# Output projection's last two weight blocks taken slice by slice, last down block in slices of 512, 320 and 192

## The diff under test

Blocks 2 and 3 of the output projection go slice by slice: after block 1 the order of (block, slice) is (2,0), (3,0), (2,1), (3,1), (2,2), (3,2). The sums and the scale of a slice are finished after its block 3 units, and the 16 products of that slice are put behind the units that follow, three to a unit instead of four. The earlier chunks' backlog of squares is taken slice by slice too. In the last down block the slices are 512, 320 and 192 tokens wide instead of 448, 384 and 192, with the buffers that follow from it.

```diff
-        SEG = [(0, 342), (342, 107), (449, 64), (513, 171), (684, 149), (833, 193)]
+        SEG = [(0, 342), (342, 171), (513, 171), (684, 149), (833, 193)]
...
-        backlog = [(dc, wi) for dc in range(4) for wi in range(3)]
         todo = []
         stq = []
-        for cbk, w, wkey in blocks:
+        backlog = [(dc, wi) for wi in range(3) for dc in range(4)]
+        bw = {cbk: (w, wkey) for cbk, w, wkey in blocks}
+        for cbk, wi in ((1, 0), (1, 1), (1, 2), (2, 0), (3, 0), (2, 1), (3, 1), (2, 2), (3, 2)):
+            w, wkey = bw[cbk]
+            c0, n = PW[wi]
             if cbk == 3:
-                for wi, (c0, n) in enumerate(PW):
-                    dve(lambda e, c0=c0, n=n: e.tensor_copy(accb[:, c0:c0 + n], acc[:, c0:c0 + n]),
-                        [("acc", wi)], [("accb", wi)])
-            for wi in range(3):
-                for dc in range(4 * cbk, 4 * cbk + 4):
-                    wout_unit(dc, wi, w, wkey)
-                    if cbk < 3:
-                        if backlog:
-                            stat_unit(*backlog.pop(0))
-                        stat_unit(dc, wi)
-                        continue
-                    if len(stq) > 1:
-                        stat_mm(*stq.pop(0))
+                dve(lambda e, c0=c0, n=n: e.tensor_copy(accb[:, c0:c0 + n], acc[:, c0:c0 + n]),
+                    [("acc", wi)], [("accb", wi)])
+            for dc in range(4 * cbk, 4 * cbk + 4):
+                wout_unit(dc, wi, w, wkey)
+                if len(stq) > (1 if cbk == 3 and dc > 12 else 0):
+                    stat_mm(*stq.pop(0))
+                if cbk < 3:
+                    if backlog:
+                        stat_unit(*backlog.pop(0))
+                    stat_unit(dc, wi)
+                else:
                     stat_sq(dc, wi)
                     stq.append((dc, wi))
-                    for fn_ in todo[:4]:
-                        fn_()
-                    del todo[:4]
-            if cbk == 1:
+                for fn_ in todo[:3]:
+                    fn_()
+                del todo[:3]
+            if (cbk, wi) == (1, 2):
                 u2T = A.alloc("u2T", R_A, 32 * UT, BF16, "p (k t) -> p k t", t=UT)
...
-            W = ((0, 448), (448, 384), (832, 192))
+            W = ((0, 512), (512, 320), (832, 192))
...
-                mm(ps(SB[0], 448), ones, accdb, True, True, [("ones", 0), ("accdb", 0)], [("ps", SB[0])])
+                mm(ps(SB[0], 512), ones, accdb, True, True, [("ones", 0), ("accdb", 0)], [("ps", SB[0])])
...
-                act(sqb[dc % 4], hT[:, dc, 1 + t0:1 + t0 + n], AF.Square, hk, [("sqb", dc % 4)])
+                act(sqb[dc % 4][:, 0:n], hT[:, dc, 1 + t0:1 + t0 + n], AF.Square, hk, [("sqb", dc % 4)])
```

More of the change, by code:

```diff
@@ L1226, in down_block @@
                 ws.append((si, slots[si][:, 0:2 * nch * 512].rearrange("p (q j c) -> p q j c", q=2, c=512)))
-            W = ((0, 448), (448, 384), (832, 192))
+            W = ((0, 512), (512, 320), (832, 192))
             o = R_A
-            sqd = [A.alloc("sqd", o + i * 1792, 1792, F32) for i in range(3)]; o += 5376
+            sqd = [A.alloc("sqd", o + i * 2048, 2048, F32) for i in range(3)]; o += 6144
             sqb = [A.alloc("sqb", o + i * 768, 768, BF16) for i in range(4)]; o += 3072
             hg = A.alloc("hg", o, 12288, F32, "p (k t) -> p k t", t=192); o += 12288
-            accd = A.alloc("accd", o, 1792, F32); o += 1792
-            accdb = A.alloc("accdb", o, 896, BF16); o += 896
-            rd = [A.alloc("rd", o + i * 1792, 1792, F32) for i in range(3)]; o += 5376
+            accd = A.alloc("accd", o, 2048, F32); o += 2048
+            accdb = A.alloc("accdb", o, 1024, BF16); o += 1024
+            rd = [A.alloc("rd", o + i * 2048, 2048, F32) for i in range(3)]; o += 6144
+            assert o <= R_A + 32 * UT
             preload(AF.Exp, 1)
```

## The program it belongs to

```python
h = h + jnp.einsum('bse,ed->bsd', mix, w_out[l])
u2 = rmsnorm(h, norm2_g[l])
up = jnp.einsum('bsd,df->bsf', u2, w_up[l])
up = depthwise_conv_centred(up, conv_w[l], conv_b[l])
gate, val = up[..., :D_FF], up[..., D_FF:]
h = h + jnp.einsum('bsf,fd->bsd', jax.nn.silu(gate) * val, w_down[l])
return rmsnorm(h, final_g)
```

## Where the time went without the edit

| | before |
|---|---|
| time, median of 3 | 1540.74 us (1540.3 to 1612.31) |
| the profiled execution: its time, the span of its slowest core | 1540.67 us, 1539.1 us |
| spans of the 8 cores | 1532.3 to 1539.1 us |
| granted TensorE clock, mean of a core | 0.985 to 0.988 |
| TensorE matmul, weight load busy | 95%, 57% of the span |
| VectorE, ScalarE, GpSimd busy | 46%, 30%, 5% of the span |
| chain that ended last | TensorE 88%, DMA 4%, VectorE 4%, issue 2%, ScalarE 1% |

### One profiled run, no edit

How to read it: one execution, slowest core, us unless ns; L and a number is a source line. 1 busy time by engine, 2 the same in 40 slices (tenths; PEclk the granted TensorE clock), 3 DMA queues, 4 the chain that set the end, 5 groups by cost and what they waited for, 6 DMA issues and landing times.

```text
span 1539.1 us, 25354 instructions; the slowest of 8 cores (1532.3 to 1539.1 us)
## 1 busy us (share of the span) xinstructions
PE 1460.5 (95%) x10115; PEld 884.7 (57%) x10115; DVE 707.4 (46%) x979; ACT 455.5 (30%) x795; POOL 69.7 (5%) x97
## 2 busy tenths in 40 slices
PE   5789899899879998999999999999999999999996
PEld 2344444567658665666654466664456665446655
DVE  2166377634455548444442244443234444223477
ACT  3256351377763222222210022220012222002244
POOL 1112110000000000000000000000000000000000
PEclk9899999999989999999999999999999999999999
DMA  9886314301407622253234442524444424255205
GB/s 217 155 192 170 79 32 91 56 1 38 102 1 189 114 56 55 56 101 65 55 69 82 93 86 55 97 42 82 75 90 77 89 42 83 53 100 108 56 13 207
DMA packets 44117, 131.74 MB, mean 86 GB/s; under 512 B 3809, under 2 KB 15074, under 8 KB 43874
## 3 DMA queue, kind: packets, MB, share of 16 engines
q0 software_dynamic: 23856, 90.44, 32.1%
q1 hardware_dynamic: 19858, 38.63, 7.8%
q10 hardware_dynamic: 288, 1.05, 0.4%
HBM read 212.16 MB, written 8.39 MB: 143 GB/s over the span
## 4 chain that ended last, share of the span: by engine, by line
PE 88%; DMA 4%; DVE 4%; issue 2%; ACT 1%; SPq 0%; DVEq 0%; ACTq 0%; POOL 0%; POOLq 0%
PE psum L213 87%; DMA arena<-xT_own 2%; DVE arena L235 2%; ACT arena L229 1%; DVE arena L241 1%; DMA arena<-xT_oth 1%; PE psum L217 1%; DMA arena<-rope 1%; DVE arena L907 0%; DVE arena L239 0%; DVE arena L257 0%; SPq L260 0%; DVE arena L252 0%; DVEq L1418 0%; DVEq L173 0%
## 5 line engine op out<-in xcount | busy, mean ns | idle before, releaser
L213 PE MATMUL psum<-arena 128*128 128x344 bf16 (+8 forms) x9881 | 1451.7, 307 | 67.2 <-ACT arena L229 19.9
L213 PEld LDWEIGHTS psum<-arena 128*128 128x128 bf16 x9881 | 869.3, 98 | 631.5 <-issue 97.0
L241 DVE SCALAR_TENSOR_TENSOR arena<-psum,arena 128x1026 f32<-128x1026 f32 (+1 forms) x208 | 248.8, 1203 | 352.1 <-ACT arena L229 331.8
L229 ACT ACTIVATE arena<-psum,arena 128x1026 f32<-128x1026 f32 (+6 forms) x127 | 130.0, 1026 | 761.0 <-PE psum L213 760.3
L235 DVE TENSOR_TENSOR arena<-psum,arena 128x512 f32<-128x512 f32 (+8 forms) x250 | 163.4, 658 | 284.9 <-PE psum L213 222.2
L229 ACT ACTIVATE arena<-arena 128x4 f32<-128x4 f32 (+11 forms) x284 | 156.8, 566 | 203.9 <-DVE arena L235 137.5
L229 ACT ACTIVATE arena<-psum 128x1024 bf16<-128x1024 f32 (+5 forms) x271 | 170.6, 665 | 108.7 <-PE psum L213 71.0
L235 DVE TENSOR_TENSOR arena<-arena 128x256 f32<-128x256 f32 (+10 forms) x265 | 168.7, 666 | 41.4 <-ACT arena L229 17.3
L245 DVE TENSOR_SCALAR arena<-arena 128x1024 bf16<-128x1024 f32 (+5 forms) x49 | 33.5, 705 | 69.1 <-DMA arena<-xT_own 38.6
L241 DVE SCALAR_TENSOR_TENSOR arena<-arena 128x342 bf16<-128x342 f32 (+4 forms) x100 | 55.5, 602 | 4.7 <-ACT arena L229 3.0
L260 POOL DMA_DIRECT2D arena<-wup x22 | 16.4, 743 | 561.3 <-PE psum L213 540.6
(11 more groups left out here) (22 smaller groups left out, 16.5 us busy)
## 6 DMA issues: line engine op xcount, KB each, us to landing
arena<-wup POOLq DMA_DIRECT2D x22, 2048.0 KB, 14.3
arena<-wdn POOLq DMA_DIRECT2D x12, 1536.0 KB, 10.6
arena<-xT_nat SPq DMA_DIRECT2D x16, 513.0 KB, 12.6
arena<-win POOLq DMA_DIRECT2D x4, 2048.0 KB, 26.3
arena<-xT_oth SPq DMA_DIRECT2D x16, 512.0 KB, 5.4
arena<-wout POOLq DMA_DIRECT2D x4, 2048.0 KB, 21.2
arena<-xT_own SPq DMA_DIRECT2D x14, 513.0 KB, 11.4
y<-arena SPq DMA_DIRECT2D x12, 384.0 KB, 3.0
```

Of the source, the lines that this page charges most:

```text
L213: return S_.op("pe", lambda e: e.matmul(out, lhsT, rhs, start=start, stop=stop, skip_group_check=skip), reads, writes)
L229: return S_.op("act", lambda e: e.activation(out, in_, func, **kw), reads, writes)
L241: return dve(lambda e: e.scalar_tensor_tensor(out, in0, scalar, in1, op0, op1), reads, writes)
```

## Measured

Change in run time: -0.41%.

| | before | after |
|---|---|---|
| time, median of 6 runs | 1541.16 us (1540.3 to 1612.31) | 1535.51 us (1532.8 to 1800.79) |
| ratio to before, 95% interval | | 0.9959 (0.9948 to 0.997) |
| the profiled execution: its time, span of its slowest core | 1540.67 us, 1539.1 us | 1536.72 us, 1535.2 us |
| spans of the 8 cores | 1532.3 to 1539.1 us | 1522.0 to 1535.2 us |
| granted TensorE clock, mean of a core | 0.985 to 0.988 | 0.984 to 0.991 |

The highest time of either kernel is of a run in which a die was disturbed; the ratio leaves such runs out. The ratio is 6.3 us less on 1541, with an interval of 4.6 to 8.0.

What follows compares the result with a forecast made beforehand. It took TensorE to bound both changed places, except where VectorE feeds it. Terms of 2.9 + 0.4 + 0.45 + 0.9 = 4.7 us off 1540.7 gave 1536.0 us, in a range of 1532.5 to 1539.5 us.

Steps and rivals of the forecast that it cites:

- The first group's wait costs 2.9 us, and goes: Start of the up projection: the first matmul group stops waiting for the second slice's products on VectorE, 2.9 us less.
- The second slice's products end with the third slice of the third weight block (block 2): Output projection, slice by slice: the second slice's products finish with block 2's third slice and are out of the way.
- The third slice's 16 products are covered by four groups of 16 matmuls: After the output projection's last units: 16 products, 7.8 us, stay behind, hidden by four groups of 16 matmuls, 9.7 us.
- A wait of 0.39 us goes, and 0.45 us of sums by matmul, 0.84 us together: Last down block: the wider first slice fills the 0.39 us wait for the last activation; sums by matmul fall 0.45 us.
- The second slice comes level, nothing won or lost: Last down block, second slice: TensorE's chunk becomes 1.22 us, VectorE's add and product about 1.2 us; no gain or loss.
- The third slice wins 0.9 us over four steps: Last down block, third slice, VectorE-paced: three products take about 1.45 instead of 1.67 us, 0.9 us less over four steps.
- VectorE, loaded with three products to a unit, could make the units longer: Output projection, blocks 2 and 3: 24 units 0.12 us longer, 2.9 us, part of a slower case of 1543.4 us.

## Afterwards

### Why the prediction was right

It named 1536.0 us, 4.7 us less, as the sum of four terms; the kernel took 1535.51 us, 0.9959 of before (0.9948 to 0.997). The mechanism was right in the larger part. That forecast and median lie only 0.5 us apart is in part luck: five of the six runs spread from 1532.8 to 1536.7 us, and one term that came to nothing was made up by others that were too small.

The main cause of the outcome is that the first matmul group of the up projection no longer waits for the second token slice's products on VectorE. The stage around it, from the output projection's last edge tile to TensorE's restart after the first convolution, fell from 109.20 to 106.13 us, and the new order put in alone gave the same 106.13 us and 0.9972 of the time. When the 16 products were held back in the changed kernel until the output projection was through, that stage took 113.62 us on the slowest core. With eight products instead of four behind each unit of the old order, the stage did not shorten (112.30 us): VectorE had no free time there, and the new order gives it some by having the second slice's sums ready earlier.

Point by point:
- *The first group's wait costs 2.9 us, and goes.* Right. It was 3.07 us on the slowest cores, 3.05 to 3.15 on six of the eight. The first wait alone cost 0.69 us from the start of one matmul to the next, where the forecast took the 0.52 of the row. On two cores of before the stage took 110.16 and 110.17 us, since TensorE's clock fell during the wait; there the gain was 4.0 us.
- *The second slice's products end with the third slice of the third weight block (block 2).* Too early, at no cost. At three to a unit 16 products need six units, and that slice has four; seven ran behind units of the last block's third slice, the last at 589.12 us, 1.0 us ahead of the last unit's add.
- *The third slice's 16 products are covered by four groups of 16 matmuls.* Nearly. They end at 601.09 us and the last matmul of the third token slice's first group follows at 601.23, 0.30 us later than it could, so the chain passes through them. Nothing was lost against before, where they took the same 7.85 us behind the same sum and that matmul came 0.29 us late.
- *A wait of 0.39 us goes, and 0.45 us of sums by matmul, 0.84 us together.* Too high; the step that failed is the first of the two. Up to the third slice the last down block fell from 45.15 to 44.85 us, by 0.30. The old wait did go, 0.55 us from start to start of the matmuls. But the first slice's sum is multiplied behind two chunks of the second slice, and with 320 columns these are over sooner, so TensorE waits for the sum's last add on VectorE, 0.51 us from start to start, and another 0.10 us at 1495.45. So this term came to nothing, where 0.4 us was forecast: the prediction did not look at what two shorter chunks had covered. The sums held: 14 of the 16 fall in this part, the first slice's own sum is 64 columns wider, and the matmuls became 0.35 us less.
- *The second slice comes level, nothing won or lost.* Right. Its adds come 1.22 us apart, the pace that was given for TensorE, which ran there without a break that its row shows (161 matmuls); VectorE's add and product of 0.49 and 0.74 us fill that time.
- *The third slice wins 0.9 us over four steps.* Somewhat low. It fell from 16.51 to 15.38 us, by 1.13; a step takes 1.86 instead of 2.05 us, and where two products stand in a step, they take 1.01 instead of 1.14.
- *VectorE, loaded with three products to a unit, could make the units longer.* It did not: one unbroken run of 751 matmuls goes through them, the units' matmuls start 0.144 us apart as before, and 2.55 us in which VectorE has nothing to do stand behind the last unit's add.

The sum of what was read, 4.7 us, stands against 4.5 us in the two stages of the slowest cores, and 5.2 us as the mean over all 8 cores (first stage to last products, 1032.28 and 1027.10 us). The 0.7 us between these two are the clock: two cores of before lost 1.0 us each in the wait that is gone, and two cores of after kept their clock behind the first convolution and were 1.7 us faster there than the other six. The ratio says 6.3 us, with an interval of 4.6 to 8.0, which holds 4.7 and 5.2; what of the 6.3 lies above them was not settled. For scale, the code ahead of the change varies by more than that: within one execution the first stage began between 486.8 and 499.9 us on the 8 cores. The slices alone had a ratio of 1.0006 (0.998 to 1.0032), while their block was 1.44 us shorter in the trace.

### What to carry to other kernels

When a norm's products stand between two matmul stages, look at which columns the first group of the next stage reads: a group that overlaps two token slices waits for both, and putting the last weight blocks slice by slice moves all but the last slice's products under matmuls. Handing the same work out faster at the end does not help an engine that is already full, and it delays what stands behind it in the queue. When a slice is made narrower, count again what its first chunks covered. Take the cost of a wait from the start of one matmul to the start of the next: the idle time in a row (0.52 us here) was less than what the wait cost (0.69 us).

### What the runs showed of the hardware

A wait of TensorE can cost more than its length, because the granted clock can fall in it. In the kernel before, the first group was paced at one matmul per 0.49 us for some 3 to 4 us. Core 6 fell from 1.00 to a mean of 0.63 in the four microseconds from 586 and core 5 kept 1.00 in the same wait (windows of before, core 6 and then core 5; columns: window, length, busy time of TensorE, weight load, VectorE, ScalarE, GpSimd with counts, granted clock, DMA share, GB/s):

```profile
586.00:590.00 4.00, 3.44 (x12) 1.56 (x12) 2.12 (x6) 0.94 (x2) 0.00 (x0) 0.63 1.06 213
```
```profile
590.00:594.00 4.00, 2.36 (x9) 0.86 (x9) 3.82 (x10) 0.39 (x1) 0.00 (x0) 1.00 0.53 87
```

It cost core 6 1.0 us (110.16 instead of 109.20 us). With the second slice's products held back in the changed kernel, eight matmuls ran in the four microseconds from 590, and in the next four the clock was 0.50, the lower of its two levels (1.2 of 2.4 GHz). The Trainium skill, "TensorE: Matmul & The Clock Gate", section "A second HAM failure mode: psum-queue depth-cycling", tells of a kernel in which small idle pieces between matmul groups were frequent enough to send the clock back and forth between its two levels. The row of core 6 (0.63) agrees; core 5 had the same idle pieces and kept 1.00, so here they could bring the clock down and did not have to.

The same wait can go either way. After the 2.19 us wait for the first convolution, core 6 of the changed kernel had a clock of 0.57 in the next four microseconds and core 0 had 1.00:

```profile
606.00:610.00 4.00, 3.95 (x16) 2.24 (x17) 3.50 (x3) 2.21 (x2) 0.00 (x0) 0.57 0.36 73
```
```profile
606.00:610.00 4.00, 4.00 (x30) 2.67 (x28) 2.86 (x3) 1.58 (x2) 0.00 (x0) 1.00 0.03 5
```

From there to the last gate product core 6 took 861.18 us and core 0 859.49, 1.7 us less for the same code. All eight cores fall in these two groups: the six whose clock fell behind that wait took 861.14 to 861.19 us, the two that kept 1.00 took 859.49. So spans of single cores differ by more than this change's smaller part gives, and stages between fixed events, core by core, show what the total time cannot.
